# A two-layer hybrid trunk: the order of the first mixer's opening work on ScalarE, VectorE and GpSimd

**Trace summary.** One profiled execution on the slowest core, in us unless ns is written; L12 is line 12 of the kernel. 1 busy time (PEld: TensorE's weight loads), 2 busy tenths in 40 slices (PEclk: granted clock), 3 DMA queues, 4 the chain that ended last, 5 costly groups with the idle time before them and its releaser, 6 DMA issues.

```text
span 1684.9 us, 24129 instructions
## 1 busy us (share of the span) xinstructions
PE 1639.9 (97%) x8880; PEld 1381.3 (82%) x8880; DVE 1364.2 (81%) x1134; ACT 1063.9 (63%) x894; POOL 446.1 (26%) x541
## 2 busy tenths in 40 slices
PE   7989999999999999999999999999999999999998
PEld 3877888999989788878888888888888888888886
DVE  3999775455569977688888888888888988888888
ACT  4345455444455455567777777777777777777775
POOL 5996801999242541224000000000000000000200
PEclk9999999999999999999999999999999999999999
DMA  8443556556544454479999999999999999999994
GB/s 292 156 148 123 175 185 199 182 177 227 164 155 143 157 157 162 162 267 393 387 387 382 369 379 389 366 386 383 369 389 382 372 385 378 375 386 369 391 395 191
DMA packets 212458, 481.55 MB, mean 286 GB/s; under 512 B 7936, under 2 KB 32640, under 8 KB 212144
## 3 DMA queue, kind: packets, MB, share of 16 engines
q1 hardware_dynamic: 207456, 463.34, 76.4%
q0 software_dynamic: 4512, 16.78, 2.7%
q10 hardware_dynamic: 432, 0.65, 0.1%
HBM read 473.40 MB, written 7.34 MB: 285 GB/s over the span
## 4 chain that ended last, share of the span: by engine, by line
PE 67%; DVE 2%; ACT 1%; issue 0%; DVEq 0%; ACTq 0%
PE ps L655 20%; PE ps L657 20%; PE ps L656 20%; PE ps L1298 1%; PE ps L701 1%; PE ps L702 1%; PE ps L703 1%; DVE w_lo L286 1%; PE ps L876 0%; PE ps L1374 0%; PE ps L1251 0%; ACT w_hi L280 0%; DVE keybias L2134 0%; PE ps L1355 0%; DVE keybias L2132 0%
## 5 line engine op out<-in xcount | busy, mean ns | idle before, releaser
L286 DVE TENSOR_TENSOR w_lo<-raw,w_hi 128x2048 fp32r<-128x2048 f32 (+1 forms) x433 | 1004.2, 2322 | 239.1 <-ACT w_hi L280 237.3
L280 ACT ACTIVATE w_hi<-raw 128x2048 fp32r<-128x2048 f32 (+1 forms) x433 | 830.2, 1918 | 425.5 <-PE ps L657 326.9
L655 PE MATMUL ps<-w_hi,xg_hi 128*128 128x512 f32 x896 | 354.4, 396 | 1.2 <-DVE w_lo L286 1.2
L657 PE MATMUL ps<-w_hi,xg_lo 128*128 128x512 f32 x896 | 349.5, 390 | 0.0
L656 PE MATMUL ps<-w_lo,xg_hi 128*128 128x512 f32 x896 | 349.0, 390 | 0.0
L655 PE MATMUL ps<-w_hi,hidT_hi 128*128 128x512 f32 x520 | 203.8, 392 | 1.9 <-DVE hidT_lo L2423 1.8
L657 PE MATMUL ps<-w_hi,hidT_lo 128*128 128x512 f32 x520 | 202.5, 389 | 0.0
L656 PE MATMUL ps<-w_lo,hidT_hi 128*128 128x512 f32 x520 | 202.4, 389 | 0.0
L657 PEld LDWEIGHTS ps<-w_hi,xg_lo 128*128 128x128 f32 x896 | 168.2, 188 | 35.8
L655 PEld LDWEIGHTS ps<-w_hi,xg_hi 128*128 128x128 f32 x896 | 168.3, 188 | 35.4 <-DVE w_lo L286 1.6
L656 PEld LDWEIGHTS ps<-w_lo,xg_hi 128*128 128x128 f32 x896 | 168.5, 188 | 33.4
(11 more groups left out here) (416 smaller groups left out, 2384.9 us busy)
## 6 DMA issues: line engine op xcount, KB each, us to landing
raw<-moe_w SPq DMA_DIRECT2D x336, 1024.0 KB, 6.0
raw<-w_in SPq DMA_DIRECT2D x44, 1024.0 KB, 5.8
raw<-ffn_w SPq DMA_DIRECT2D x33, 1024.0 KB, 5.3
raw<-w_o SPq DMA_DIRECT2D x8, 1024.0 KB, 4.9
raw<-w_out_a SPq DMA_DIRECT2D x4, 1024.0 KB, 4.8
raw<-w_out_c SPq DMA_DIRECT2D x4, 1024.0 KB, 4.8
raw<-w_out_b SPq DMA_DIRECT2D x4, 1024.0 KB, 7.0
raw<-w_in SPq DMA_DIRECT2D x4, 904.0 KB, 9.4
```

The lines of the kernel that those rows point to most:

```text
L280: act.activation(w_hi[:, n % SPLIT, 0:width], raw[:, n % RAW, 0:width], ACT.Copy)\
L286: dve.tensor_tensor(w_lo[:, n % SPLIT, 0:width], raw[:, n % RAW, 0:width], w_hi[:, n % SPLIT, 0:width].bitcast(F32), ALU.subtract)\
L655: pe.matmul(dst, x_hi, hi, start=first, stop=False, skip_group_check=True)
L657: return pe.matmul(dst, x_lo, hi, start=False, stop=last, skip_group_check=True)
```

**Old kernel.**

| | before |
|---|---|
| time, median of 3 | 1689.0 us (1686.88 to 1690.24) |
| profiled execution: time, span | 1686.65 us, 1684.9 us |
| TensorE busy (matmul) | 1639.9 us, 97% of the span |
| VectorE busy | 1364.2 us, 81% |
| ScalarE busy | 1063.9 us, 63% |
| GpSimd busy | 446.1 us, 26% |

**Computes.**

```python
h = rmsnorm(x, ln1_g[layer])
proj = h @ w_in[layer]
a_u, a_b, a_c, s_u, q, k, v, qi, ki, wi, gates = split_columns(proj)
y_a = short_conv_mixer(a_u, a_b, a_c, conv_w[layer]) @ w_out_a[layer]
# S5: step sizes, decays, angles, and factors folded into the in and out matrices
dt = jnp.exp(log_dt)[:, None]
mag = jnp.exp(lr * dt)
ang = li * dt
ab_re, ab_im = mag * jnp.cos(ang), mag * jnp.sin(ang)
coef_re = ((ab_re - 1.0) * lr + ab_im * li) / (lr * lr + li * li)
# attention: the indexer's queries and keys are rotated, scored, and the best 64 keys chosen
qi = rope(q_idx, cos, sin); ki = rope(k_idx[:, :, None, :], cos, sin)[:, :, 0]
```

**Patch.** The load of the first norm's gain row moves from ScalarE's queue to SyncE's, behind the two loads of x. TensorE gets 18 products of the identity with itself ahead of the first mixer, into a bank that nothing reads then. On ScalarE the step sizes and decays move behind the first norm and its turned copies, and the first late split (piece 6) moves behind the copies of keys, values and the turned input matrix. On VectorE the folds stand ahead of the low part of piece 6, not behind it. On GpSimd the first two levels of powers stand ahead of the index rotation, and the next two ahead of the norm and rotation of the attention's heads.

```diff
@@ sync
             for b in range(BLOCKS):
                 sp.dma_start(x_tok[:, b, :], x[0][b * P:(b + 1) * P, :]).then_inc(S[f"x_loaded{b}"], 16)
+            sp.dma_start(gain_row, gains[0].partition_broadcast(P)).then_inc(S["gain_loaded0"], 16)
@@ tensor
             pe.wait_ge(S["consts"], 3)
+            for _ in range(18):
+                pe.matmul(ps[:, 7, 0:P], ident[:, :], ident[:, :], start=True, stop=True, skip_group_check=True)
             mixer(0)
@@ scalar
             act.dma_start(par_sb[:, 0:PAR_CW], par[0][:, 0:PAR_CW]).then_inc(S["rates_loaded"], 16)
-            act.dma_start(gain_row, gains[0].partition_broadcast(P)).then_inc(S["gain_loaded0"], 16)
             act.dma_start(rope_sb[:, :, :, :], rope).then_inc(S["rope_loaded"], 16)
...
                 if layer == 0:
-                    step_sizes(0)
-                    decays(0)
                     root_table()
                     norm(0, 0)
                     norm(0, 1)
                     turned_full()
+                    step_sizes(0)
+                    decays(0)
                     turned_hi(0, 0, S["hT_ps"], 0, S["hT_hi_done"])
                     turned_hi(0, 1, S["hT_ps"], 0, S["hT_hi_done"])
-                    sp(6)
...
                 if layer == 0:
                     copy_bT()
+                    sp(6)
                     sp(7)
@@ vector
                     invert_den(0)
-                    chunk(6)
                     dve.wait_ge(S["par_loaded0"], 16)
                     s5_fold(dve, own, 0)
                     s5_out_next(dve, own)
+                    chunk(6)
                     chunk(7)
@@ gpsimd
                     s5_transfer(pool, own, 0)
                     own.step(pool.memset(state[:, :, :, 0], 0.0))
                     pool.memset(k0[:, :, :], 0.0).then_inc(S["pads_zero"], 1)
+                    s5_powers(pool, own, 0, 2)
                 index_rope(layer)
                 if layer == 0:
-                    s5_powers(pool, own, 0, 2)
+                    s5_powers(pool, own, 2, 4)
                 norm_and_rope(layer)
                 if layer == 0:
-                    s5_powers(pool, own, 2, 7)
+                    s5_powers(pool, own, 4, 7)
```

**Estimate beforehand.** TensorE, 97% busy, was taken to bound the kernel. A shorter front against rotated heads 5 us later, partly swallowed by the 4.5 us wait, summed to about 3 us more: 1692 us, range 1685 to 1697 us.

**After the run.** The edit hardly moved the run time (+0.48%).

| | before | after |
|---|---|---|
| time, median of 5 | 1689.38 us | 1697.78 us (1694.44 to 1700.58) |
| ratio | | 1.0048, 95% interval 1.0037 to 1.0058 |
| profiled execution: time, span | 1686.65 us, 1684.9 us | 1694.44 us, 1692.7 us |
| TensorE busy (matmul) | 1639.9 us | 1647.5 us |
| VectorE busy | 1364.2 us | 1359.7 us |

The kernel is slower by about 8.4 us (0.48%), outside the range given. VectorE and GpSimd are busy for less time than before. Of TensorE's 7.6 us more, 6.2 us are the 18 new products ahead of the first mixer, which run in time in which it had waited before. So the kernel has no more useful work to do; the time went into waiting and into TensorE's clock.

The account below looks back on a forecast made before the run.

Parts of the forecast that it names:

- the front gets shorter: Start of the first mixer: ScalarE starts without the exponentials, so TensorE's first projection starts some 2.5 us earlier.
- first scaled row: First norm's first scaled row, at 9.16 us before, should come about 2 us sooner.
- The warm-up products: TensorE's added products ahead of the first mixer: they save perhaps 0.4 us of slow transposes.
- The late step sizes: Step sizes behind the turned copies and a 1.28 us table load: at about 13.5 us instead of 4.80 us.
- the decay chain: GpSimd's chain for the decays, 15.5 or 14 us long: ends near 27.5 us instead of 20.51 us.
- The powers: First two levels of powers on GpSimd, ahead of the index rotation, beside VectorE's folds and splits: last to about 42 us.
- The rotation itself: GpSimd's index rotation behind the powers: 6.5 us, to about 48 us; TensorE gets the rotated heads 5 us later.
- VectorE's second score: VectorE's score that waits for TensorE: about 2 to 4 us later than before.
- VectorE would be some 8 us ahead: VectorE has its folds and splits behind it some 8 us sooner when the rotated heads come.
- the wait of 4.5 us ahead of the convolution's product: TensorE's wait for VectorE's convolution product: swallows what TensorE alone loses of the 5 us, not what VectorE loses.
- The clock as a rival: Half clock behind TensorE's wait, raised after the result: filling the wait gains about 2 to 3 us; no chance given.
- The strongest way to the other side: GpSimd's small operations slip between folds, rotation ends by 43 us, VectorE 3 to 4 us ahead at the convolution: 1685 us.

**Why the prediction was wrong in size and right in direction.**

The forecast was 1692 us, 3 us more than before, within 1685 to 1697 us; the kernel took 1697.78 us. The main cause, shown: in the changed order GpSimd computes the first two levels of powers ahead of the index rotation, and they run from 28.9 to 44.3 us, because the step sizes that they hang on come 9.4 us later (at 14.2 us) and VectorE folds and splits beside them almost the whole time (to 42.9 us). TensorE then gets the rotated heads at 50.96 us instead of 43.03 us, waits 11.8 us for them, and works on at half clock; VectorE, which waits for TensorE's second index product, is 8.0 us late at the convolution's product, and the kernel is 8.4 us slower (1697.78 against 1689.38 us). With GpSimd's order alone put back the changed kernel took 1685.22 us, faster than before by 0.24%; with step sizes and decays alone put back ahead of the norm, 1688.59 us; and with GpSimd's new order alone in the old kernel, 1687.87 us. Neither half alone makes the kernel slower than before; together they cost 8 us. That does not make the new order free in the changed kernel: with the step sizes put back TensorE still waited 3.0 us for the heads.

Point by point, in the order of the forecast:

- That the front gets shorter was right, but the size was high. The norm's first scaled row was to come 2 us sooner and came 1.2 us sooner (9.16 to 7.98 us), since VectorE waited 1.20 us for the gain row, which the change had put behind x. The warm-up products were to save 0.4 us of slow transposes, an estimate given without a row; behind them the transposes kept TensorE busy for 2.6 us instead of 3.9 us, and 0.6 us was saved from the first scaled row to the first projection; the products were not tested alone. That projection was to start 2.5 us sooner and started 1.8 us sooner (13.88 to 12.08 us). This costs nothing in the end, because TensorE waits for the heads anyway.
- The late step sizes were forecast near 13.5 us and the end of the decay chain near 27.5 us; measured were 14.2 and 28.0 us (the start of the chain's last operation). Right, but 0.5 to 0.7 us short: the turned copies ahead of them ended at 12.88 us, not near 12.
- The powers were to last to about 42 us; they lasted to 44.3 us. This is the first term that was clearly too small. The mechanism, that GpSimd's tiny operations crawl beside VectorE's large ones, was right and is shown three ways: the same operations took 5.2 us beside an idle VectorE, 11.4 us beside the folds, and 15.5 us beside folds and two splits.
- The rotation itself was sized right (6.5 us forecast, 44.39 to 50.91 us measured). With the two points above, TensorE got the heads 7.9 us late, where 5 us had been forecast (42 and 6.5 us make 48.5 us, 5.5 us late, which the forecast rounded down).
- The step that failed is the next: VectorE's second score was to be 2 to 4 us late, and it was 6.5 us late (61.71 to 68.25 us). Of the sum, 7.9 us come from the heads, not 5; another 1.3 us come from TensorE's clock, for which the forecast had no term: from the turn of the heads to the second index product TensorE took 15.05 us, against 13.74 us before; and 2.7 us are taken off, by which VectorE used to come late to that score itself. That VectorE would be some 8 us ahead with its folds and splits by then was right (its next operation starts at 42.87 instead of 50.66 us) and is why it could only wait. From the second score to the convolution's product another 1.4 us were added, which was not traced further.
- That the wait of 4.5 us ahead of the convolution's product swallows what TensorE alone loses, and not what VectorE loses, was right: the wait was still 3.1 us, and the loss of the span, 7.8 us, is about VectorE's delay at that product, 7.96 us.

The clock as a rival was tested by filling TensorE's wait with 54 products that nobody reads. The granted clock stayed at full, the stretch from the heads to the second index product fell to 10.41 us, the second score was 2.3 us late instead of 6.5 us, and the kernel took 1693.15 us, 0.24% more than before. So about half of the measured loss can be had back without moving the rotation at all. Of the rest, 2.7 us stand at the convolution's product as lateness; in the profile of that run more is lost in the dense stage, and its cause is open. Not all of what the products gave back was lost by the change, though: the old kernel too ran at half clock for some microseconds there (13.74 us against 10.41 us for the same stretch). Filling the wait of the old kernel was not tried.

The strongest way to the other side, small operations that slip between the folds so that VectorE is 3 to 4 us ahead at the convolution's product, did not happen with the powers in front. A lead of that size came only with the powers put back behind the rotation, where that product was 3.4 us early and the kernel took 1685.22 us.

The page GPSIMD Engine Reference of the Trainium skill, section Key points, says that GpSimd shares its SBUF interfaces with VectorE and that they contend when a VectorE instruction has two SBUF inputs; the trace agrees, with three operations of 16 columns that took 2.61 us beside a split that reads two such inputs, and 0.57 us beside an idle VectorE.

**What to carry to other kernels.**

Before a piece of work is moved into an engine's idle time, see whether another part of the same change fills that time: here GpSimd's 12 us of idling were given to a later chain and to the powers at once. Work that another engine waits for should stand ahead of work that fills gaps, above all where the gap-filler is many tiny GpSimd operations beside long VectorE ones, which stretched 5.2 us to 15.5 us. And a wait on TensorE should be priced twice: for its length, and for a stretch behind it at half clock, which came behind the 11.8 us wait here, and not behind every short one.

**What the runs showed of the hardware.**

TensorE's clock cost more than expected. In the changed kernel TensorE stood still from about 39 to 51 us, the granted clock fell to 0.50 (1.2 GHz) in the 44 to 52 us window and stayed there up to about 60 us, though the engine was busy again from 51 us; one block of 32 products that began at half clock took 8.78 us, and 7.17 us at full clock. With products of no use in the wait, the clock stayed at 1.00 (2.4 GHz) and the time fell by 4.1 us. The Trainium skill's page TensorE: Matmul & The Clock Gate, section What's actually happening, says that the clock is halved or not by how busy the engine has lately been; these two traces agree with it, but the kernel before also fell to half (0.57 on average from 44 to 52 us) behind a wait of only 1.84 us, in a stretch that the trace shows as busy throughout. Nor did the length of a short wait settle it: in the dense stage TensorE waits 1.82 us for the low half of the hidden rows in both kernels, and behind that wait the clock stayed at 1.00 before (350 to 360 us) and read 0.75 and 0.90 after (355 to 360 and 360 to 365 us), where the lag rose from 8.5 to 10.0 us. Why it fell in one and not in the other is open.
